# Nine tile homes, five early fetches and another order of the last inner activations in the last stage of a mixture-of-experts block

**Trace summary.** How to read it: one execution, slowest core, us unless ns; L and a number is a source line. 1 busy time by engine, 2 the same in 40 slices (tenths; PEclk the granted TensorE clock), 3 DMA queues, 4 the chain that set the end, 5 groups by cost and what they waited for, 6 DMA issues and landing times.

```text
span 2644.3 us, 50979 instructions
## 1 busy us (share of the span) xinstructions
PE 2598.9 (98%) x11816; PEld 2141.1 (81%) x11817; DVE 1771.2 (67%) x2561; ACT 1234.8 (47%) x1753; POOL 1321.0 (50%) x1090
## 2 busy tenths in 40 slices
PE   7999999999999999998999999999999999999998
PEld 6888888888888888876888888888888888888886
DVE  5544565556555555678777877777777767767758
ACT  3233332232333233326665665666666655656633
POOL 3000002220122002368887887778878777777753
PEclk9999999999999999998999999999999999999999
DMA  7223423442344334538988988889898878888888
GB/s 294 96 95 103 149 98 112 152 151 99 115 134 144 122 102 127 191 122 267 284 257 243 295 275 242 261 220 279 253 278 249 276 211 243 254 231 235 240 246 295
DMA packets 183231, 531.32 MB, mean 201 GB/s; under 512 B 37498, under 2 KB 55724, under 8 KB 183184
## 3 DMA queue, kind: packets, MB, share of 16 engines
q1 hardware_dynamic: 97664, 350.71, 36.7%
q0 software_dynamic: 65008, 162.14, 26.1%
q10 hardware_dynamic: 20512, 17.89, 2.2%
HBM read 435.34 MB, written 125.53 MB: 212 GB/s over the span
## 4 chain that ended last, share of the span: by engine, by line
PE 50%; DMA 2%; DVE 1%; issue 1%; DVEq 0%; POOL 0%; ACT 0%; ACTq 0%; POOLq 0%; SPq 0%; PEldq 0%
PE ps_gu L1896 11%; PE ps_gu L1894 11%; PE ps_gu L1895 11%; PE ps_y L1896 5%; PE ps_y L1895 5%; PE ps_y L1894 5%; PE ps_h L1950 1%; DMA expert_raw<-acc_odd 0%; DMA acc_odd<-outs_home,sidx 0%; DVE expert_lo L2118 0%; DMA out<-acc_tile 0%; DMA rows_home<-h_dram,gidx 0%; POOL rows_home L1819 0%; DVE expert_raw L2223 0%; DMA first_pad<-h_dram 0%
## 5 line engine op out<-in xcount | busy, mean ns | idle before, releaser
L1819 POOL DMA_INDIRECT rows_home<-h_dram,gidx x648 | 819.2, 1264 | 197.5 <-issue 196.6
L2118 DVE TENSOR_TENSOR expert_lo<-expert_raw,expert_hi 128x1024 f32 (+1 forms) x390 | 459.9, 1220 | 131.6 <-ACT expert_hi L1982 128.4
L1894 PE MATMUL ps_gu<-expert_hi,xl 128*128 (+1 forms) x1352 | 528.3, 391 | 11.7 <-DVE xl L2134 7.3
L1896 PE MATMUL ps_gu<-expert_hi,xh 128*128 (+1 forms) x1352 | 528.1, 391 | 0.0
L1895 PE MATMUL ps_gu<-expert_lo,xh 128*128 (+1 forms) x1352 | 527.6, 390 | 0.0
L1213 DVE TENSOR_TENSOR ul<-rows_home,uh 128x1024 fp32r<-128x1024 f32 x185 | 226.7, 1225 | 409.8 <-ACT uh L959 405.8
L131 POOL TENSOR_SCALAR rstd<-mean 128x1 f32<-128x1 f32 x29 | 7.4, 254 | 848.0 <-ACT junk L978 847.7
L1982 ACT ACTIVATE expert_hi<-expert_raw 128x1024 f32 (+1 forms) x390 | 391.5, 1053 | 36.5 <-issue 36.0
L662 PE MATMUL ps_t<-hh,ul 128*128 128x512 f32 x1024 | 401.9, 392 | 3.8 <-DVE hl L1451 3.8
L663 PE MATMUL ps_t<-hl,uh 128*128 128x512 f32 x1024 | 399.3, 390 | 0.0
L664 PE MATMUL ps_t<-hh,uh 128*128 128x512 f32 x1024 | 399.2, 390 | 0.0
(11 more groups left out here) (414 smaller groups left out, 3983.7 us busy)
## 6 DMA issues: line engine op xcount, KB each, us to landing
expert_raw<-experts SPq DMA_DIRECT2D x396, 512.0 KB, 5.8
rows_home<-units SPq DMA_DIRECT2D x190, 512.0 KB, 3.2
rows_home<-h_dram,gidx POOLq DMA_INDIRECT x656
h_dram<-outs_home ACTq DMA_DIRECT2D x17, 512.0 KB
acc<-x SPq DMA_DIRECT2D x4, 2048.0 KB, 8.6
expert_raw<-acc_odd SPq DMA_DIRECT2D x16, 512.0 KB, 8.0
expert_raw<-x POOLq DMA_DIRECT2D x14, 512.0 KB, 4.1
acc_odd<-outs_home POOLq DMA_DIRECT2D x13, 512.0 KB, 13.0
```

The source lines that it names most:

```text
L1819: nc.gpsimd.indirect_dma_start(xs[s][:, g * DQ:(g + 1) * DQ], None, h2_quarters, bass.IndirectOffsetOnAxis(ap=gidx[s][:, g:g + 1], axis=0) ...
L1894: nc.tensor.matmul(out_, sl, vh, start=first, stop=False)
L1896: return nc.tensor.matmul(out_, sh, vh, start=False, stop=last)
L2118: V.tensor_tensor(l_, raw[:, p, :], h_, ALU.subtract).then_inc(piece_ready, 1)
```

**Timings so far.**

| what | value |
|---|---|
| time, median of 3 runs | 2647.88 us (2647.46 to 2652.79) |
| time of the profiled execution | 2646.03 us |
| its span in the trace | 2644.3 us |
| TensorE (PE) busy | 2598.9 us, 98% of the span |
| VectorE (DVE) busy | 1771.2 us, 67% |
| ScalarE (ACT) busy | 1234.8 us, 47% |
| GpSimd (POOL) busy | 1321.0 us, 50% |
| HBM, mean over the span | 212 GB/s |

**Task.**

```python
def rmsnorm(x, g):
    r = lax.rsqrt(jnp.mean(x * x, axis=-1, keepdims=True) + EPS)
    return x * r * g

def swiglu(h, w_gate, w_up, w_down):
    return (jax.nn.silu(h @ w_gate) * (h @ w_up)) @ w_down
...
    x = x + merged @ w_o
    h2 = rmsnorm(x, g_ffn).reshape(b * s, d)
    shared = swiglu(h2, s_gate, s_up, s_down)
    routed = routed_experts(h2, w_router, router_bias, e_gate, e_up, e_down)
    x = x + (shared + routed).reshape(b, s, d)
    return rmsnorm(x, g_final)
```

**Modification.** The tiles get nine homes: the two buffers of the gathered rows (`xs`) become homes 7 and 8. Five even tiles in place of three are fetched before the wait for the last scatter into `acc_odd`, and four odd ones directly behind it. Both halves of a tile count on one semaphore. For the last two shared tiles the order changes on ScalarE and VectorE: the sigmoid, the hidden values and their split of the last tile come ahead of the square, root and scale of a tile that is being finished.

```diff
@@ -65,7 +65,8 @@
 LINE = 16
 Q = 4
 DQ = D // Q
-TILES = 7
+TILES = 9
+LANDINGS = 7
 ODDS = 4
 ROWS = S
 LISTS = NE + 2
@@ -1677,7 +1678,7 @@
         hth = [sb(f"hth{s}", [P, 2, P], F32R) for s in range(2)]
         htl = [sb(f"htl{s}", [P, 2, P], F32R) for s in range(2)]
         y = [hand.outs[:, s, :] for s in range(2)]
-        tile_acc = [raw[:, 0, :], raw[:, 1, :]] + [sb(f"acc_tile{k}", [P, D]) for k in range(3)] + [y[0], y[1]]
+        tile_acc = [raw[:, 0, :], raw[:, 1, :]] + [sb(f"acc_tile{k}", [P, D]) for k in range(3)] + [y[0], y[1], xs[0], xs[1]]
         tile_odd = [raw[:, 2 + k, :] for k in range(ODDS)]
         gfin = sb("gfin", [P, D])
         first_pad = sb("first_pad", [P, 2, 4])
@@ -1711,10 +1712,10 @@
         y_ready = sem("y_ready")
         y_out = hand.y_out
         rows_in = [sem(f"rows_in{s}") for s in range(2)]
-        tile_in = [sem(f"tile_in{k}") for k in range(TILES)]
-        odd_in = [sem(f"odd_in{k}") for k in range(ODDS)]
+        tile_in = [sem(f"tile_in{k}") for k in range(LANDINGS)]
         z_summed = sem("z_summed")
-        tile_out = [sem(f"tile_out{k}") for k in range(TILES)]
+        tile_out = [sem(f"tile_out{k}") for k in range(NT - TILES)]
+        rest_out = sem("rest_out")
         last_out = sem("last_out")
         z_added = sem("z_added")
         z_eps = sem("z_eps")
@@ -1781,23 +1782,31 @@
             def load_even(t):
                 k = t % TILES
                 if t >= TILES:
-                    sp.wait_ge(tile_out[k], t // TILES * 16)
-                sp.dma_start(tile_acc[k][:, :], acc_tiles[0][FINAL[t][0]]).then_inc(tile_in[k], 16)
+                    sp.wait_ge(tile_out[t - TILES], 16)
+                if t >= LANDINGS:
+                    sp.wait_ge(tile_in[t % LANDINGS], t // LANDINGS * 32)
+                if t == 7:
+                    sp.wait_ge(xs_turned, n * 2 + AHEAD)
+                    for s in range(2):
+                        sp.wait_ge(xs_in[s], n * 64 + 192)
+                    carry(sp, marks)
+                sp.dma_start(tile_acc[k][:, :], acc_tiles[0][FINAL[t][0]]).then_inc(tile_in[t % LANDINGS], 16)
 
             def load_odd(t):
                 k = t % ODDS
                 if t >= ODDS:
                     sp.wait_ge(z_summed, t - ODDS + 1)
-                sp.dma_start(tile_odd[k][:, :], acc_tiles[1][FINAL[t][0]]).then_inc(odd_in[k], 16)
-
-            for t in range(3):
+                sp.dma_start(tile_odd[k][:, :], acc_tiles[1][FINAL[t][0]]).then_inc(tile_in[t % LANDINGS], 16)
+
+            for t in range(5):
                 load_even(t)
             sp.wait_ge(y_out[1], n * 16 + 16)
             carry(sp, marks)
-            for t in range(3):
+            for t in range(4):
                 load_odd(t)
-            for t in range(3, NT):
-                load_even(t)
+            for t in range(4, NT):
+                if t > 4:
+                    load_even(t)
                 load_odd(t)
 
             sp.wait_ge(z_normed, NT - 1)
@@ -1867,7 +1876,8 @@
                 k = t % TILES
                 pool.wait_ge(z_normed, t + 1)
                 carry(pool, marks)
-                pool.dma_start(out_tiles[FINAL[t][0]], tile_acc[k][:, :]).then_inc(tile_out[k], 16)
+                pool.dma_start(out_tiles[FINAL[t][0]], tile_acc[k][:, :]).then_inc(
+                    tile_out[t] if t < NT - TILES else rest_out, 16)
 
             pool.drain()
             for t in range(NT - 2):
@@ -1882,8 +1892,9 @@
                     store(t + 1)
             tile_root(NT - 2)
             tile_root(NT - 1)
-            for k in range(TILES):
-                pool.wait_ge(tile_out[k], len(range(k, NT - 2, TILES)) * 16)
+            for t in range(NT - TILES):
+                pool.wait_ge(tile_out[t], 16)
+            pool.wait_ge(rest_out, (TILES - 2) * 16)
 
 
         @block.tensor
@@ -2088,10 +2099,15 @@
                                       "(k r) t -> r k t", r=PQ)).then_inc(rows_in[s], 16)
 
             for t in range(2, NSH):
-                gate_sigmoid(n * 2 + t, t % 2)
+                if t < NSH - 1:
+                    gate_sigmoid(n * 2 + t, t % 2)
                 if t + 2 < NSH:
                     x_high(n * 2 + (t + 2), t % 2, (t + 2 - AHEAD) // 2 * 64 + 64 if t + 2 >= AHEAD else None)
-                hidden_high(n * 2 + (t - 1), (t - 1) % 2)
+                if t < NSH - 1:
+                    hidden_high(n * 2 + (t - 1), (t - 1) % 2)
+                if t == NSH - 2:
+                    gate_sigmoid(n * 2 + (t + 1), (t + 1) % 2)
+                    hidden_high(n * 2 + t, t % 2)
                 if t == NSH - 1:
                     hidden_high(n * 2 + t, t % 2)
                 if t + 4 < NSH:
@@ -2191,8 +2207,7 @@
             def sum_tile(t):
 
                 k = t % TILES
-                dve.wait_ge(tile_in[k], (t // TILES + 1) * 16)
-                dve.wait_ge(odd_in[t % ODDS], (t // ODDS + 1) * 16)
+                dve.wait_ge(tile_in[t % LANDINGS], (t // LANDINGS + 1) * 32)
                 return V.tensor_tensor(tile_acc[k][:, :], tile_acc[k][:, :], tile_odd[t % ODDS], ALU.add
                                        ).then_inc(z_summed, 1)
 
@@ -2224,7 +2239,7 @@
                                        scalar=rstd[:, s:s + 1], in1=gfin[:, cols], op0=ALU.mult, op1=ALU.mult
                                        ).then_inc(z_normed, 1)
 
-            for t in range(1, NSH):
+            for t in range(1, NSH - 2):
                 hidden(n * 2 + t, t % 2)
                 plain = t - 3 in PLAIN_AFTER
                 if 3 <= t <= LATE:
@@ -2236,8 +2251,6 @@
                 hidden_low(n * 2 + (t - 1), (t - 1) % 2)
                 if t + 3 < AHEAD:
                     x_turn(n * 2 + (t + 3), (t + 3) % 2, n * 64 + ((t + 3) // 2 + 1) * 64)
-                if t > LATE:
-                    sum_tile(POS[t - 1])
                 if 2 <= t <= LATE:
                     sum_tile(POS[t - 2])
                 if t >= 2:
@@ -2250,13 +2263,24 @@
                         scale(POS[t - 3] + 1)
                 if t == LATE:
                     sum_tile(POS[t - 1])
-                if LATE <= t < NSH - 1:
+                if t == LATE:
                     add_eps(POS[t - 2])
                     scale(POS[t - 2])
-            hidden_low(n * 2 + (NSH - 1), (NSH - 1) % 2)
+            t = NSH - 2
+            hidden(n * 2 + t, t % 2)
+            hidden_low(n * 2 + (t - 1), (t - 1) % 2)
+            add_shared(t - 2)
+            sum_tile(POS[t - 1])
+            hidden(n * 2 + (t + 1), (t + 1) % 2)
+            hidden_low(n * 2 + t, t % 2)
+            add_eps(POS[t - 2])
+            add_shared(t - 1)
+            hidden_low(n * 2 + (t + 1), (t + 1) % 2)
+            scale(POS[t - 2])
+            sum_tile(NT - 2)
+            add_shared(t)
             sum_tile(NT - 1)
             add_eps(NT - 3)
-            add_shared(NSH - 2)
             scale(NT - 3)
             for h in range(2):
                 add_half(h)
```

**Effect.** The kernel needs nearly the same time, 0.23% more.

The kernel became slower: 2655.49 us (median of 14 runs, 2647.83 to 2660.72) against 2648.36 us before (14 runs, 2644.88 to 2652.79). The ratio is 1.0023, with a 95% interval of 1.0015 to 1.0032; that is 6.1 us, 4.0 to 8.5. The ratios and their intervals are estimated from all runs and are not the quotients of the medians, which lie 7.1 us apart here.

A forecast was written before the change was run, and what follows sets the result against it. With TensorE, VectorE and the DMA engines all nearly full in the last stage, only waits that TensorE or VectorE shows could be won: -3 us at the end, +1 us at the scatter, so 2646 us, 2642 to 2650 eight times in ten.

The forecast's parts named there:

- Putting the last inner activations first: End of the last stage: TensorE's 3.93 us pause and most of its clock loss go; the end comes some 3 us sooner.
- the 5 us that I gave it: TensorE near the end of the last stage: pause and most of the clock loss gone, some 5 us.
- 4.05 us of idle time of VectorE less 1 us: End of last stage: VectorE wins idle 1.73 + 1.36 + 0.96 us; about 1 us returns waiting for TensorE or the root.
- VectorE's wait of 1.73 us for a tile: Near the end: VectorE idles for a tile whose fetch waited for a store to free its home; counted as won.
- The two early fetches: During the last scatter: 1.05 MB more, 4.6 us of traffic, shared with the scatter, delays everything behind by about 1 us.
- Nine homes only let fetches go sooner: Last stage: with nine homes the awaited tile's fetch is issued two stores sooner, removing VectorE's 1.73 us wait.
- The way to a slower kernel that I did name: Last scatter: two fetches hold it up by nearly 4.6 us, giving 2650 us; slower by over 0.2% had chance 0.10.

**Why the prediction was wrong.**

I forecast about 2 us less, from 3 us won at the end of the last stage and 1 us lost at its start (the stage is counted from the issue of the last scatter). Measured were 6.1 us more (ratio 1.0023, 1.0015 to 1.0032).

**The main cause.** The stage has no room on its DMA engines (shares of 1.0 to 1.1 in most of it, before the change too), and the change lets fetches of tiles go out sooner that nobody yet waits for, in front of transfers that TensorE does wait for. This happens in two places. One part: with nine homes (buffers that even halves land in) in place of seven, tiles are fetched sooner, and these fetches meet the rows of the coming shared blocks, which ScalarE fetches. The eleventh even tile goes out 38.8 us after the scatter's issue in place of 47.9, and so ahead of the rows of the last block (45.3 us) and no longer behind them. One such row transfer took 18.8 us where the slowest before took 8.4, ScalarE waited 3.96 us for it, and TensorE paused 2.86 us and then worked at a granted clock down to 0.50. Making those tile fetches wait for the rows, with all else as in the changed kernel, took the ratio from 1.0023 to 1.0004, 5.0 us; in the kernel with nine homes and three early fetches a like wait took it from 1.0011 to 0.9996, 4.0 us. By the ratios, nine homes cost 5.3 us with three early fetches (0.9991 to 1.0011) and 4.2 us with five (1.0007 to 1.0023). The other part: with five early fetches in place of three, the last scatter took 9.3 to 10.2 us up to the first odd fetch, against 6.3 to 8.3 us with three, and TensorE paused 1.9 to 2.5 us early in the stage where it paused at most 0.7. In ratios, the five early fetches cost 4.2 us with seven homes (0.9991 to 1.0007), 3.2 us with nine (1.0011 to 1.0023) and 2.1 us where the tile fetches waited for the rows (0.9996 to 1.0004, with three such waits in the one kernel and two in the other). Each of these differences is uncertain by some 3.4 us to either side, so the last two are not clear of noise by themselves. That both parts are there is shown; which is the larger is not.

**The sum closes on TensorE.** With only the last inner activations put first, its two pauses in the stage are 0.55 and 0.45 us, and the stage takes 91.3 us. In the changed kernel they are 2.31 and 2.86 us, 4.2 us more in all. Behind the pauses some 3.2 us go to the lower clock: busy time times the missing part of the granted clock, in windows of 2 us, is 1.0 + 0.6 behind the first and 0.2 + 1.0 + 0.4 behind the second. Together that is 7.4 us, and the stage of 98.8 us is 7.5 us longer. This new order had won 3.0 us of the 94.3 us before the change, so the changed kernel's stage is 4.5 us longer than before.

Step by step:

- *Putting the last inner activations first shortens the end by about 3 us: the way was right, the sum met its number by luck.* With this alone the stage went from 94.3 to 91.3 us, the kernel to a ratio of 0.9991 (0.9982 to 1.0001), and the 3.93 us pause to 0.45 us. TensorE's last product ended 5.7 us sooner after the scatter's issue, near the 5 us that I gave it, and the work behind it took 2.7 us longer. But I added the 3 us up from 4.05 us of idle time of VectorE less 1 us, and of those 4.05 us the wait of 1.73 us for a tile stayed, as 1.53 us; without it the sum would have given some 1.3 us.
- *VectorE's wait of 1.73 us for a tile goes with nine homes, and this is a gain: the wait went, the gain did not exist.* With the new order and seven homes VectorE still waits 1.53 us there. With the new order, nine homes, three early fetches and the tile fetches held back it does not. Both stages take 91.3 us. TensorE is busy without a break from 2600 to 2620 us in the kernel before, so an idle VectorE there cost nothing.
- *The two early fetches cost about 1 us: mis-sized.* They cost 2 to 4 us by the ratios. I set their traffic at 4.6 us and the share of it that delays the scatter at 1 us, which no row gave; the scatters with five are 2.6 us slower in the mean. And I did not see that the shift reaches TensorE as a pause with a lower clock behind it: in the kernel with seven homes and five early fetches 2.54 us, with 0.83 as the clock of that stretch of 10 us.
- *Nine homes only let fetches go sooner: this is the step that failed.* I took an earlier fetch for free and asked only which wait it removes, not which transfers of another queue it would meet. The rows of the shared blocks, 20 transfers of 128 KB, stood nowhere in the sum, and delaying them cost 4 to 5 us. The way to a slower kernel that I did name, the early fetches holding the scatter up by nearly 4.6 us to 2650 us, is real but only the other part.

The Trainium skill, page "DMA: Bandwidth & Descriptors", section "Queues, rings and completion order", says that SyncE and ScalarE each have a queue of their own on the same 16 DMA engines, and that each engine takes the queues it has work for in turn, a packet at a time. The profile of the changed kernel counts the packets, MB and share of the 16 engines of both queues in the stretch from 2535 us to the end:

```profile
q1 hardware_dynamic: 5040, 17.83, 41.5%
...
q10 hardware_dynamic: 5440, 2.62, 9.5%
```

The second is ScalarE's: 20 times 128 KB are its 2.62 MB. That is 0.48 KB a packet, against 3.5 KB on the queue of the tile fetches. If a turn moved one of the packets that the profile counts, the rows would get about a seventh of the tiles' bytes for as long as tiles are queued (an estimate from these counts and that page of the Trainium skill). By the same section of the Trainium skill a packet holds several descriptors, typically some 9 to 17, and nothing here shows that it is what the profile counts as one. The late rows fit such turns, but no run here separates taking turns from the engines being simply full.

What stays open: the shares of the two parts are known to some 3 us only, as each ratio has an interval of about 2.4 us to either side; the pauses and stages come from one profile of each kernel; and which rows come late, and by how much, differs from kernel to kernel: with seven homes and the new order alone one row transfer took 12.5 us too and ScalarE waited 1.18 us for it, and with nine homes and the held fetches one took 13.3 us, but TensorE did not pause there in either.

**What to carry to other kernels.**

Where the DMA engines are full, a fetch that is let go earlier is not free: ask which transfer of another queue it will run beside, and whether an engine on the critical path waits for that one; two waits that made tile fetches later gave back 5.0 of the 6.1 us here. Where a row shows idle time, ask first whether the engine that sets the pace stood still at that place: a 1.73 us wait of VectorE was worth nothing beside a TensorE that never paused.

**What was unexpected of the hardware.**

- A median hid the cause: the row transfers landed in 5.6 us in the median after and in 6.2 us before, while the slowest took 18.8 against 8.4 us.
- The clock does not fall behind each pause of the same length. Behind pauses of TensorE of 2.31, 2.54 and 2.86 us, and behind one of 1.92 us (0.83 in its stretch of 10 us), the granted clock fell; behind one of 2.49 us, in the kernel with nine homes and three early fetches, it stayed at 1.00 in each window of 2 us.
- The issue of the last scatter lay between 2550.0 and 2555.5 us in seven profiles, and of the 5.5 us between the two kernels 5.4 were there already at the first fetch of a tile, ahead of which nothing was changed. That is nearly as much as the whole effect of 6.1 us, so a stage was better compared from an event at its own start than by the span.
